# Expert outputs of a routed layer: weighted at the copy and added to the residual in DRAM by accumulating indirect DMAs, in place of stored slot rows, gathers and a sum on the engines

## Chip, cores, metric
One core of a Trainium2 chip. The metric is the device time of one execution in microseconds; a lower one is better. The engines are named as in the profile: PE (TensorE), DVE (VectorE), ACT (ScalarE), POOL (GpSimd), SP (SyncE, which here only issues DMAs).

## What is computed
One layer over 640 tokens of 1024 features (128 context tokens and 512 latent tokens): a state-space and pooling mixer with a residual, then a layer of 16 experts of which every token uses 2, a residual, and a last norm. The change concerns the end of it. `c` is the modulation vector (one for context tokens, one for latent tokens), so `gate2` has two values, each a row of 1024.

```python
h2 = rmsnorm(x, norm2_w) * (1.0 + scale2) + shift2
# routed_moe: t = h2 as (tokens, 1024), two experts per token, gates that sum to 1
g = jnp.einsum("td,edf->tef", t, w_gate)
u = jnp.einsum("td,edf->tef", t, w_up)
a = jax.nn.silu(g) * u * combine[..., None].astype(g.dtype)
out = jnp.einsum("tef,efd->td", a, w_down)
x = x + gate2 * out
y = rmsnorm(x, final_norm_w)
```

So y needs, for each token, two expert rows, each times its gate, their sum times `gate2`, plus the residual `x`. All is float32.

## The kernel before
The program is written out by hand for each engine, with semaphores between them. Up to the routing: projections, convolution, scan, output projection. The output projection runs over five tiles of 128 tokens; for each, DVE finishes the residual `x1[:, j, :]`, forms `h2`, PE turns it for the router, and ACT stores `h2` to `h2_dram` (L1148).

Routing (L1762 to L1829, DVE): counts, ranks and a slot for each of the 1280 (token, expert) pairs. Slots stand in tiles of 128, and a tile consists of up to four units of 32 slots; an expert has room for 2 to 5 units by its rank in the number of tokens (`RANK_UNITS`), experts run in `RUN_ORDER`. `TILES` lists the tiles (17 with the loop's), `UNITS` the 47 units that are unrolled; the last expert's four units are in a device loop whose count depends on the data (once here), 51 units in all. One matrix product (L861) turns the slot numbers into `token_of`, the token in each slot; `UNFILLED` slot rows of `slot_out` are cleared by POOL early on (L1344).

Expert stage, for each unit v (32 tokens): PE computes gate and up products with the tokens as the stationary operand, four column groups side by side on 128 partitions (`gate_up`, L882), ACT applies silu, DVE multiplies (`activate`, L1841), PE turns the result (L887), and computes the down product for the unit before (`down`, L895) into `psb[6 + v % 2]`: partition 32 g + t holds columns 256 g to 256 g + 255 of token t. DVE copies it to `yo` (`copy_out`, L1844); ACT stores a tile's units from there to `slot_out` in four DMAs (`store`, L1187). Before a tile's first copy into a `yo` buffer DVE waits for the store of the tile two before, `s_yst`. PE waits for `s_yo` of unit v - 2 before it writes a bank anew. POOL gathers the token rows of tile q from `h2_dram` by indirect DMA (L1376) when PE has turned tile q - 2 (`s_xtp`). SP loads the expert weights, six blocks of 1 MB each, into 16 slots, each when PE has finished with what was in it.

End: when all stores have landed, POOL issues ten indirect gathers, two for each of the five token tiles (L1401); ACT multiplies the first by its gate (`weigh`, L1243), DVE adds the second times its gate (`mix`, L1892), POOL or DVE multiplies by the `gate2` row (L1409, L1900), DVE adds to `x1` (`residual`, L1901), ACT squares and sums (L1251), DVE scales (`final_norm`, L1909), SP stores y (L504).

## Time and profile before

| | us |
|---|---|
| median of 3 runs | 986.18 (985.52 to 986.61) |
| the profiled execution | 986.62 |
| its span, first to last instruction | 984.40 |
| PE busy | 858.6 (87% of the span) |
| DVE busy | 368.0 (37%) |
| ACT busy | 166.6 (17%) |
| POOL busy | 221.8 (23%) |
| mean granted TensorE clock | 0.947 of full speed |

The profiled execution is one of the program's executions; what it took beyond its span (2.2 us) lies before the first and after the last instruction. Busy time doesn't count waiting, nor the issuing of DMAs. A busy engine is no bound by itself: what counts is which wait ends last in a stage, and so the rows below go stage by stage. The landing time of a DMA is counted from the start of its issue.

### The profile page before, as it was taken

What the parts mean: (1) busy time and instruction counts of PE and PEld (TensorE: products, weight loads), DVE (VectorE), ACT (ScalarE), POOL (GpSimd) and SP (SyncE); (2) the same over time, 40 slices, a digit from 0 to 9 for tenths busy, and PEclk for the clock granted to TensorE, in tenths of its full rate; (3) what the DMA queues carried; (4) which work ended last, traced back from release to release, by engine and by line L of the source; (5) the groups of instructions that cost most, each with busy time, mean ns of one, the idle gap of its engine ahead of it and who ended that gap; (6) DMA issues with size and microseconds to landing.
All of it is one profiled execution on the core that took longest, in us unless ns stands there. A gap on an engine that the chain in (4) does not pass through costs nothing.

```text
span 984.4 us, 18375 instructions
## 1 busy us (share of the span) xinstructions
PE 858.6 (87%) x7969; PEld 491.2 (50%) x7969; DVE 368.0 (37%) x651; ACT 166.6 (17%) x367; POOL 221.8 (23%) x255
## 2 busy tenths in 40 slices
PE   1899999999899999999999972499998999999900
PEld 1655555555545555554445542255555555555500
DVE  1431004543683799873223527011111111111128
ACT  4121001121312222220000210011111111111123
POOL 0169999400233333320000000100000000000062
PEclk9999999999999999999999985699999999999965
DMA  9932755950310000295000011989989999998262
GB/s 357 414 137 95 311 194 188 351 216 7 123 42 0 1 1 1 94 371 200 21 22 21 21 62 46 380 334 357 362 308 418 336 390 399 388 406 311 82 234 107
DMA packets 39551, 199.61 MB, mean 203 GB/s; under 512 B 4720, under 2 KB 13872, under 8 KB 22320
## 3 DMA queue, kind: packets, MB, share of 16 engines
q1 hardware_dynamic: 22032, 162.82, 42.1%
q0 software_dynamic: 6224, 22.55, 6.5%
q10 hardware_dynamic: 11216, 13.08, 4.0%
q8 instruction: 63, 1.03, 0.4%
q14 instruction: 16, 0.13, 0.0%
HBM read 176.37 MB, written 22.05 MB: 202 GB/s over the span
## 4 chain that ended last, share of the span: by engine, by line
PE 55%; DVE 11%; DMA 3%; issue 2%; POOL 1%; ACT 1%; ACTq 0%; POOLq 0%; DVEq 0%
PE bank L882 18%; PE bank L782 13%; PE bank L895 8%; PE bank L646 6%; DMA slot_out<-yT 2%; PE bank L872 2%; PE bank L887 1%; DVE ex L1559 1%; PE bank L684 1%; DVE xs L1612 1%; DVE ex L1892 1%; DMA yT<-h_dram,token_of 1%; PE bank L835 1%; POOL ex L1367 1%; DVE ex L1575 1%
## 5 line engine op out<-in xcount | busy, mean ns | idle before, releaser
L574 PE MATMUL bank<-hT,ring 128*128 128x512 f32 (+1 forms) x640 | 180.7, 442 | 1.5 <-DMA ring<-w_ring 1.5
L574 PEld LDWEIGHTS bank<-hT,ring 128*128 128x128 f32 x640 | 96.6, 194 | 73.5 <-issue 71.0
L1376 POOL DMA_INDIRECT yT<-h_dram,token_of x17 | 16.6, 979 | 423.6 <-PE bank L872 236.4
L1841 DVE TENSOR_TENSOR bcT<-bcT,bank 128x128 f32<-128x128 f32 x51 | 14.6, 287 | 176.3 <-ACT bcT L1182 176.3
L646 PE MATMUL bank<-ring,hT 128*128 128x512 f32 x160 | 75.2, 604 | 4.5 <-DVE ex L1583 2.2
L882 PE MATMUL bank<-ex,yT 128*32 128x256 f32 x1216 | 74.7, 388 | 0.8 <-DVE yT L1837 0.8
L882 PE MATMUL bank<-ring,yT 128*32 128x256 f32 x1248 | 75.1, 381 | 0.0
L782 PE MATMUL bank<-ring,yT 128*128 128x512 f32 x160 | 70.2, 593 | 0.8 <-DVE yT L1621 0.8
L1367 POOL TENSOR_TENSOR ex<-ex,dts 128x512 f32<-128x512 f32 x40 | 44.3, 1108 | 99.9 <-ACT ex L1116 99.7
L882 PEld LDWEIGHTS bank<-ex,yT 128*32 128x32 f32 x1216 | 37.5, 112 | 27.3 <-issue 2.4
L882 PEld LDWEIGHTS bank<-ring,yT 128*32 128x32 f32 x1248 | 37.9, 110 | 25.4 <-issue 0.3
L782 PEld LDWEIGHTS bank<-ring,yT 128*128 128x128 f32 x160 | 30.3, 190 | 38.8 <-issue 37.8
L646 PEld LDWEIGHTS bank<-ring,hT 128*128 128x128 f32 x160 | 28.2, 190 | 31.6 <-issue 25.9
L1575 DVE TENSOR_TENSOR ex<-ex,gT 128x512 f32<-128x512 f32 x40 | 31.9, 797 | 24.3 <-POOL ex L1367 24.3
L895 PE MATMUL bank<-ex,bcT 128*32 128x256 f32 x640 | 38.2, 379 | 0.0
L1116 ACT ACTIVATE ex<-bank 128x512 f32<-128x512 f32 x40 | 23.9, 597 | 83.5 <-PE bank L733 83.4
L1179 ACT ACTIVATE bcT<-bank 128x128 f32<-128x128 f32 x51 | 14.2, 277 | 139.0 <-PE bank L887 139.0
L1746 DVE COPY bcT<-bank 128x512 f32<-128x512 f32 x10 | 6.9, 692 | 78.2 <-PE bank L782 78.2
L782 PE MATMUL bank<-ring,uT 128*128 128x512 f32 x80 | 36.1, 597 | 0.0
L782 PE MATMUL bank<-hT,uT 128*128 128x512 f32 x80 | 35.3, 594 | 0.8 <-DVE bcT L1600 0.8
L1351 POOL TENSOR_TENSOR ex<-xs,dts 128x1024 f32<-128x1024 f32 x8 | 15.1, 1901 | 87.4 <-DVE xs L1500 70.0
L1512 DVE SCALAR_TENSOR_TENSOR ex<-ex,vec 128x643 f32<-128x643 f32 x36 | 33.0, 916 | 1.3
(286 smaller groups left out, 1185.2 us busy)
## 6 DMA issues: line engine op xcount, KB each, us to landing
ex<-w_exp SPq DMA_DIRECT2D x36, 1024.0 KB, 11.8
ring<-w_exp SPq DMA_DIRECT2D x36, 1024.0 KB, 12.6
ring<-w_ring SPq DMA_DIRECT2D x13, 2048.0 KB, 10.5
yT<-w_late SPq DMA_DIRECT2D x16, 1024.0 KB, 6.5
hT<-w_exp SPq DMA_DIRECT2D x12, 1024.0 KB, 13.7
uT<-w_exp SPq DMA_DIRECT2D x12, 1024.0 KB, 15.6
slot_out<-ex POOLq DMA_DIRECT2D x13, 512.0 KB, 16.6
ex<-x SPq DMA_DIRECT2D x5, 512.0 KB, 8.0
```

Source lines behind the costliest of these rows:

```text
L574: mm = pe.matmul(o, w[:, k, (f % 4) * P:(f % 4 + 1) * P], hT[:, k, lo:hi], start=(k == 0), stop=(k == KT - 1))
L646: mm = pe.matmul(psb[6][:, :], hT[:, k, j * P:(j + 1) * P], w[:, k, :], start=(k == 0), stop=(k == KT - 1), skip_group_check=True)
L782: mm = pe.matmul(out_bank(j, hf_, c)[:, :], (yT, uT)[c][:, k, j * P:(j + 1) * P], w[:, k, :], start=(k == 0), stop=(k == KT - 1), skip_gro ...
L872: mm = pe.transpose(psb[2 + k // 4][:, (k % 4) * P:(k % 4) * P + rows], xg[b][0:rows, k * P:(k + 1) * P], ident[0:rows, 0:rows])
L882: mm = pe.matmul(psb[v % 2][g * TU:(g + 1) * TU, 0:256], xgT[b][:, k, u * TU:(u + 1) * TU], w[:, kk, g, :], start=(k == 0), stop=(k == KT ...
L895: mm = pe.matmul(psb[6 + v % 2][g * TU:(g + 1) * TU, 0:256], aT[v % 2][:, fb * TU:(fb + 1) * TU], w[:, kk, g * 256:(g + 1) * 256], start=( ...
L1116: act.activation(wbuf(i)[:, :, :, :], psb[4 + i % 2][:, :].rearrange("p (h d t) -> p h d t", h=2, d=2), ACT.Exp).then_inc(s_ex, 1)
L1351: return pool.tensor_tensor(out.rearrange("p (h d) -> p h d", d=HD), x_.rearrange("p (h d) -> p h d", d=HD), factors.unsqueeze(2).to_broad ...
L1367: pool.tensor_tensor(wbuf(i)[:, :, :, :], wbuf(i)[:, :, :, :], dt_h.unsqueeze(3).to_broadcast([P, 2, 2, P]), ALU.mult).then_inc(s_wd, 1)
L1376: pool.indirect_dma_start(xg[b][0:size * TU, :], None, h2_dram, bass.IndirectOffsetOnAxis(ap=numbers, axis=0), bounds_check=TOK - 1, oob_i ...
L1512: ins = stt(cacc[f % 2], xpad[f % 2][:, q:q + 643], wq, cacc[f % 2], ALU.mult, ALU.add)
L1575: step(tt(w.rearrange("p h d t -> p (h d) t"), w.rearrange("p h d t -> p (h d) t"), gT[:, j, hh // HG, :].unsqueeze(1).to_broadcast([P, 4, ...
```

## The change
Each unit's output leaves the bank already multiplied by what it counts for in the sum, and is added to the token's row of the residual in DRAM.

- The residual `x1` is stored to `x2_dram` beside `h2` (ACT), with 128 more rows, cleared once, for unfilled slots.
- The product that gave `token_of` gives the gate of each slot too (60 columns for 30). Unfilled slots now get the token numbers 640 to 767, so that the token gather leaves them out and the add falls on the spare rows. 16 small products spread token and gate over the partitions as `yo` has them; six DVE steps make `rows_of` (the quarter rows, token times 4 plus group), `w_ctx` and `w_lat` (the gate where the token is a context or a latent one, else zero).
- For each unit DVE forms `weight_q` = `gate2` of the context times `w_ctx` + `gate2` of the latents times `w_lat` (two instructions over 256 columns) and multiplies the bank by it on the way to `yo` (four buffers of one unit).
- POOL adds the unit to `x2_dram` by one indirect accumulating DMA of 128 rows of 256 elements. It waits for the add before to have landed, since two units can hold the same token. DVE waits for the add of unit v - 4 before it writes the buffer again. The token gather of tile q + 2 is issued at the first unit of tile q, between two adds.
- At the end SP waits for all adds, loads the five tiles with plain DMAs, ACT squares, DVE scales in place, SP stores. The ten gathers and `weigh`, `mix`, the `gate2` products, `residual` are gone.
- In the device loop POOL copies the loop's indices and weights (`idx`, `here`) after the adds so far have landed, and DVE waits for them after the loop's first activation.

```diff
-        slot_out = nc.dram_tensor("slot_out", [SLOTS, D], F32).ap()
+        x2_dram = nc.dram_tensor("x2_dram", [TOK + P, D], F32).ap()
...
+        s_acc = sem("residual_stored")
+        s_g2 = sem("gate2_rows_loaded")
+        s_rep = sem("slot_values_spread")
+        s_slot = sem("slot_weights_ready")
+        s_here = sem("loop_slot_values_ready")
+        s_sc = sem("expert_outputs_added")
+        s_wq = sem("output_weights_ready")
+        s_x2 = [sem(f"final_sum_{j}_loaded") for j in range(NJ)]
...
-        yo = [t.rearrange("p (u c) -> p u c", u=4) for t in (zf[:, 4 * D:5 * D], bf_[:, 0:D])]
+        yo = [zf[:, 4 * D + i * 256:4 * D + (i + 1) * 256] for i in range(YB)]
+        g2q = bf_[:, 0:512].rearrange("p (c n) -> p c n", c=2)
+        per_slot = bf_[:, 512:512 + 2 * MAX_TILES]
+        weight_q = bf_[:, 640:896]
...
+        rows_of = bf_[:, 1792:1792 + 4 * MAX_TILES].bitcast(I32)
+        w_ctx = bf_[:, 1912:1912 + 4 * MAX_TILES]
+        w_lat = bf_[:, 2032:2032 + 4 * MAX_TILES]
+        slot_tmp = bf_[:, 2152:2152 + 8 * MAX_TILES].rearrange("p (u n t) -> p u n t", u=4, n=2)
+        here = bf_[:, 2400:2408].rearrange("p (n u) -> p n u", n=2)
+        fnrow = gtf[:, 0:D]
...
+            sp.wait_ge(s_sc, k_loop * 64 + 16 * NV)
+            for j in range(NJ):
+                sp.dma_start(x1[:, j, :], x2_dram[j * P:(j + 1) * P, :]).then_inc(s_x2[j], 16)
             for j in range(NJ):
                 sp.wait_ge(s_fo, j + 1)
-                sp.dma_start(y_out[j * P:(j + 1) * P, :], fout[j % 2]).then_inc(s_ost[j % 2], 16)
+                sp.dma_start(y_out[j * P:(j + 1) * P, :], x1[:, j, :]).then_inc(s_ost[j % 2], 16)
...
-                mm = pe.matmul(psb[5][:, 0:MAX_TILES], at_pos[:, i, :], in_tile[:, i, :],
+                mm = pe.matmul(psb[5][:, 0:2 * MAX_TILES], at_pos[:, i, :], in_tile[:, i, :, :],
...
+            for u in range(4):
+                for g in range(AG):
+                    mm = pe.matmul(psb[5][g * TU:(g + 1) * TU, 256 + u * 64:256 + u * 64 + 2 * MAX_TILES],
+                                   ident[:, u * TU:(u + 1) * TU], per_slot, start=True, stop=True)
+            mm.then_inc(s_rep, 1)
...
+                act.dma_start(x2_dram[j * P:(j + 1) * P, :], x1[:, j, :]).then_inc(s_acc, 16)
...
+            for g in range(AG):
+                act.dma_start(g2q[g * TU:(g + 1) * TU, :, :], ada_rows[3:4, :, g * 256:(g + 1) * 256].to_broadcast(
+                    [TU, 2, 256])).then_inc(s_g2, 16)
...
-            def store(rows, b, size):
-
-                for g in range(AG):
-                    act.dma_start(slot_out[rows, g * 256:(g + 1) * 256].rearrange("(u t) c -> t u c", t=TU),
-                                  yo[b][g * TU:(g + 1) * TU, 0:size, :]).then_inc(s_yst[b], 16)
...
-            def weigh(j):
-                act.wait_ge(s_yg[j], 32)
-                ya = ygb[:, 2 * j, :]
-                act.activation(ya, ya, ACT.Copy, scale=gate[:, j:j + 1]).then_inc(s_ya, 1)
-
-            for j in range(NJ - 1):
-                weigh(j)
             for j in range(NJ):
-                if j == 1:
-                    weigh(NJ - 1)
-                act.wait_ge(s_fin, j + 1)
+                act.wait_ge(s_x2[j], 16)
...
-            for lo, hi in UNFILLED:
-                pool.dma_start(slot_out[lo:hi, :], zero_f[0:hi - lo, :]).then_inc(s_zero, 16)
+            pool.dma_start(x2_dram[TOK:TOK + P, :], zero_f).then_inc(s_zero, 16)
...
-            for q, (t, size) in enumerate(TILES):
-                if q >= 2:
-                    pool.wait_ge(s_xtp, q - 1)
+            x2_parts = x2_dram.rearrange("r (g n) -> (r g) n", g=AG)
+
+            def add_rows(numbers, b):
+
+                pool.indirect_dma_start(x2_parts, bass.IndirectOffsetOnAxis(ap=numbers, axis=0), yo[b], None,
+                                        bounds_check=(TOK + P) * AG - 1, oob_is_err=True,
+                                        compute_op=ALU.add).then_inc(s_sc, 16)
+
+            def gather_tile(q):
+                t, size = TILES[q]
                 gather(token_of[0:size * TU, t:t + 1], q % 2, size)
+
+            gather_tile(0)
+            gather_tile(1)
+            pool.wait_ge(s_acc, 16 * NJ)
+            pool.wait_ge(s_zero, 16)
+            pool.wait_ge(s_slot, 1)
+            for v, (n, q, u) in enumerate(UNITS):
+                if u == 0 and q + 2 <= NQT:
+                    pool.wait_ge(s_xtp, q + 1)
+                    gather_tile(q + 2)
+                pool.wait_ge(s_yo, v + 1)
+                if v >= 1:
+                    pool.wait_ge(s_sc, 16 * v)
+                c = TILES[q][0] * 4 + u
+                add_rows(rows_of[:, c:c + 1], v % YB)
             LB = NQT % 2
             with pool.Fori(0, k_loop) as i:
                 pool.wait_ge(s_xg[LB], i * 16 + 16 * (NQT // 2 + 1))
+                pool.wait_ge(s_sc, i * 64 + 16 * NV)
                 pool.sem_inc(s_begun, 1)
-                pool.tensor_copy(idx[:, 0:1], token_of[:, bass.ds(i + (TILES[NQT][0] + 1), 1)]).then_inc(s_idx, 1)
-                pool.wait_ge(s_idx, i + 1)
+                pool.tensor_copy(idx[:, 0:1], token_of[:, bass.ds(i + (TILES[NQT][0] + 1), 1)])
+                pool.tensor_copy(idx[:, 1:5], rows_of[:, bass.ds(i * 4 + TILES[NQT][0] * 4, 4)])
+                pool.wait_ge(s_yo, i * 4 + NV)
+                pool.sem_inc(s_begun, 1)
+                pool.tensor_copy(here[:, 0, :], w_ctx[:, bass.ds(i * 4 + TILES[NQT][0] * 4, 4)])
+                pool.tensor_copy(here[:, 1, :], w_lat[:, bass.ds(i * 4 + TILES[NQT][0] * 4, 4)]).then_inc(s_here, 1)
+                pool.wait_ge(s_here, i + 1)
                 pool.wait_ge(s_xtp, i + (NQT + 1))
                 pool.sem_inc(s_begun, 1)
                 gather(idx[:, 0:1], LB, 4)
-
-            pool.wait_ge(s_yst[LB], k_loop * 64 + 64 * (NQT // 2))
-            pool.wait_ge(s_yst[1 - LB], 64 * (NQT - NQT // 2))
-            pool.sem_inc(s_begun, 1)
-            for j in range(NJ):
-                for a in range(2):
-                    n = 2 * j + a
-                    pool.indirect_dma_start(ygb[:, n, :], None, slot_out,
-                                            bass.IndirectOffsetOnAxis(ap=ri[:, 40 + a * NJ + j:41 + a * NJ + j], axis=0),
-                                            bounds_check=SLOTS - 1, oob_is_err=False).then_inc(s_yg[j], 16)
-
-            pool.wait_ge(s_row2, 32)
-            for j in range(NJ - 1):
-                pool.wait_ge(s_mix, j + 1)
-                yb = ygb[:, 2 * j + 1, :]
-                pool.tensor_tensor(yb, yb, g2row[:, min(j, 1), :], ALU.mult).then_inc(s_gm, 1)
+                for w in range(4):
+                    v = NV + w
+                    pool.wait_ge(s_yo, i * 4 + (v + 1))
+                    pool.wait_ge(s_sc, i * 64 + 16 * v)
+                    pool.sem_inc(s_begun, 1)
+                    add_rows(idx[:, 1 + w:2 + w], v % YB)
...
+            inside, code = new(2 * NJ, MAX_TILES), new(2 * NJ)
+            step(tt(inside, reached[:, :, 0:MAX_TILES], reached[:, :, 1:MAX_TILES + 1], ALU.subtract))
+            step(tt(code, cst[:, C_TOKEN:C_TOKEN + 2 * NJ], pos, ALU.subtract))
             tt(at_pos, over(pos, P), across(cst[:, C_POS:C_POS + P], 2 * NJ), ALU.is_equal)
-            step(tt(in_tile, in_tile, over(cst[:, C_TOKEN:C_TOKEN + 2 * NJ], MAX_TILES), ALU.mult))
+            tt(in_tile[:, :, 1, :], inside, over(gate[:, :], MAX_TILES), ALU.mult)
+            step(tt(in_tile[:, :, 0, :], inside, over(code, MAX_TILES), ALU.mult))
...
             dve.sem_inc(s_pos, 1)
-            dve.tensor_copy(ri[:, 40:40 + 2 * NJ], place)
...
-            dve.tensor_copy(token_of[:, 0:MAX_TILES], psb[5][:, 0:MAX_TILES]).then_inc(s_rt, 1)
+            step(ts(per_slot[:, 0:MAX_TILES], psb[5][:, 0:MAX_TILES], cst[:, C_TOKEN:C_TOKEN + 1], 2.0 * TOK,
+                    ALU.add, ALU.add))
+            dve.tensor_copy(per_slot[:, MAX_TILES:2 * MAX_TILES], psb[5][:, MAX_TILES:2 * MAX_TILES])
+            dve.tensor_copy(token_of[:, 0:MAX_TILES], per_slot[:, 0:MAX_TILES]).then_inc(s_rt, 1)
...
-            def copy_out(v, b, u):
-                dve.tensor_copy(yo[b][:, u, :], psb[6 + v % 2][:, 0:256]).then_inc(s_yo, 1)
+            def weigh(done, ctx_col, lat_col):
+
+                ts(weight_q, g2q[:, 0, :], ctx_col, None, ALU.mult).then_inc(s_wq, 1)
+                dve.wait_ge(s_wq, done + 1)
+                stt(weight_q, g2q[:, 1, :], lat_col, weight_q, ALU.mult, ALU.add).then_inc(s_wq, 1)
+                dve.wait_ge(s_wq, done + 2)
+
+            def copy_out(v):
+                tt(yo[v % YB], psb[6 + v % 2][:, 0:256], weight_q, ALU.mult).then_inc(s_yo, 1)
 
             def unit_out(v):
                 n, q, u = UNITS[v]
+                c = TILES[q][0] * 4 + u
+                if v >= 1:
+                    dve.wait_ge(s_yo, v)
+                weigh(2 * v, w_ctx[:, c:c + 1], w_lat[:, c:c + 1])
                 dve.wait_ge(s_dn, v + 1)
-                if u == 0 and q >= 2:
-                    dve.wait_ge(s_yst[q % 2], 64 * (q // 2))
-                copy_out(v, q % 2, u)
-
+                if v >= YB:
+                    dve.wait_ge(s_sc, 16 * (v - YB + 1))
+                copy_out(v)
+
+            dve.wait_ge(s_rep, 1)
+            step(dve.tensor_copy(slot_tmp, psb[5][:, 256:512].rearrange("p (u n) -> p u n", u=4)[
+                :, :, 0:2 * MAX_TILES].rearrange("p u (n t) -> p u n t", n=2)))
+
+            def by_unit(ap):
+                return ap.rearrange("p (t u) -> p u t", u=4)
+
+            tokens, gates = slot_tmp[:, :, 0, :], slot_tmp[:, :, 1, :]
+            step(ts(by_unit(w_ctx), tokens, float(CTX), None, ALU.is_lt))
+            step(tt(by_unit(w_ctx), by_unit(w_ctx), gates, ALU.mult))
+            tt(by_unit(w_lat), gates, by_unit(w_ctx), ALU.subtract)
+            step(ts(tokens, tokens, float(AG), cst[:, C_GROUP:C_GROUP + 1], ALU.mult, ALU.add))
+            dve.tensor_copy(by_unit(rows_of), tokens).then_inc(s_slot, 1)
+            dve.wait_ge(s_slot, 1)
+            dve.wait_ge(s_g2, 16 * AG)
...
+                    if w == 0:
+                        dve.wait_ge(s_here, i + 1)
                     if w >= 1:
+                        dve.wait_ge(s_yo, i * 4 + (v - 1))
+                        weigh(i * 8 + 2 * (v - 1), here[:, 0, w - 1:w], here[:, 1, w - 1:w])
                         dve.wait_ge(s_dn, i * 4 + v)
-                        if w == 1:
-                            dve.wait_ge(s_yst[LB], i * 64 + 64 * (NQT // 2))
-                        copy_out(v - 1, LB, w - 1)
+                        dve.wait_ge(s_sc, i * 64 + 16 * (v - YB))
+                        copy_out(v - 1)
...
+                dve.wait_ge(s_yo, i * 4 + (NV + 3))
+                weigh(i * 8 + 2 * (NV + 3), here[:, 0, 3:4], here[:, 1, 3:4])
                 dve.wait_ge(s_dn, i * 4 + (NV + 4))
-                copy_out(NV + 3, LB, 3)
-
-
-            dve.wait_ge(s_row2, 32)
+                dve.wait_ge(s_sc, i * 64 + 16 * (NV + 4 - YB))
+                copy_out(NV + 3)
...
-            def mix(j):
-
-                dve.wait_ge(s_ya, j + 1)
-                ya = ygb[:, 2 * j, :]
-                yb = ygb[:, 2 * j + 1, :]
-                stt(yb, yb, gate[:, NJ + j:NJ + j + 1], ya, ALU.mult, ALU.add).then_inc(s_mix, 1)
-
-            def residual(j):
-                yb = ygb[:, 2 * j + 1, :]
-                if j < NJ - 1:
-                    dve.wait_ge(s_gm, j + 1)
-                else:
-                    dve.wait_ge(s_mix, NJ)
-                    step(tt(yb, yb, g2row[:, 1, :], ALU.mult))
-                tt(x1[:, j, :], x1[:, j, :], yb, ALU.add).then_inc(s_fin, 1)
 
             def final_norm(j):
                 dve.wait_ge(s_rs, 3 + NJ + j)
                 r = stat[:, j:j + 1]
                 step(dve.reciprocal(r, r))
-                if j >= 2:
-                    dve.wait_ge(s_ost[j % 2], 16 * (j // 2))
-                stt(fout[j % 2], x1[:, j, :], r, fnrow, ALU.mult, ALU.mult).then_inc(s_fo, 1)
+                stt(x1[:, j, :], x1[:, j, :], r, fnrow, ALU.mult, ALU.mult).then_inc(s_fo, 1)
...
             for j in range(NJ):
-                mix(j)
-                if j >= 2:
-                    residual(j - 2)
-                if j >= 3:
-                    final_norm(j - 3)
-            residual(NJ - 2)
-            final_norm(NJ - 3)
-            residual(NJ - 1)
-            final_norm(NJ - 2)
-            final_norm(NJ - 1)
+                final_norm(j)
```

## Rows read from the trace of the kernel before

**Rows 1.** The page: PE and DMA in 40 slices of 24.6 us, tenths.
```profile
PE   1899999999899999999999972499998999999900
...
DMA  9932755950310000295000011989989999998262
```

**Rows 2.** Table of stretches: a middle part of the expert stage, and the tail.
```profile
core 0: us, PE busy (x) PEld busy (x) DVE busy (x) ACT busy (x) POOL busy (x), PEclk, DMA share, GB/s
765.00:830.00 65.00, 65.00 (x1103) 36.99 (x1099) 9.83 (x26) 7.96 (x26) 3.82 (x4) 1.00 0.98 369
937.00:984.40 47.40, 0.00 (x0) 0.00 (x0) 28.07 (x22) 14.34 (x22) 21.75 (x14) 0.54 0.48 177
```

**Rows 3.** Timeline of DVE (start, us): first and last of 51 output copies.
```profile
640.79 0.42 DVE L1844 COPY yT<-bank 128x256 f32<-128x256 f32 x1 [1.13 <-PE bank L895]
...
936.64 0.42 DVE L1844 COPY yT<-bank 128x256 f32<-128x256 f32 x1 [2.13 <-PE bank L895]
```

**Rows 4.** List of waits, 641 to 937: total us, times, longest.
```profile
DVE yT L1844 <- PE bank L895: 28.0, 24, 2.1
...
DVE yT L1844 <- DMA slot_out<-yT: 16.8, 2, 10.6
...
DVE bcT L1844 <- DMA slot_out<-bcT: 12.0, 2, 6.1
...
PE bank L887 <- DVE bcT L1841: 2.9, 1, 2.9
```

**Rows 5.** DMA queues, 641 to 937: weights (q1), ACT's stores (q10); packets, MB, share.
```profile
q1 hardware_dynamic: 11826, 86.05, 73.0%
q10 hardware_dynamic: 7328, 7.74, 8.2%
```

**Rows 6.** Chain of waits and timeline of POOL: last store landed, first gather of the tail.
```profile
938.78 2.10 DMA slot_out<-yT
...
941.78 1.00 POOL L1401 DMA_INDIRECT ex<-slot_out,ri  x1 [35.59 <-DMA slot_out<-yT]
```

**Rows 7.** A 512 KB store alone (page, KB and landing us), and the last tile's end.
```profile
h_dram<-hT ACTq DMA_DIRECT2D x3, 512.0 KB, 2.6
...
978.38 1.06 ACT L1251 ACTIVATE yT<-xs 128x1024 f32<-128x1024 f32 x1 [2.31 <-DVE xs L1901]
...
980.09 1.28 DVE L1909 SCALAR_TENSOR_TENSOR ring<-xs,stat,ring 128x1024 f32<-128x1024 f32 x1
```

**Rows 8.** Timeline from the slot product to the first token turn.
```profile
610.22 0.46 DVE L1813 TENSOR_TENSOR yT<-yT,cst 128x300 f32<-128x300 f32 x1
...
610.79 4.47 PE L861 MATMUL bank<-yT 128*128 128x30 f32 x20 [11.99 <-DVEq L1814]
...
615.30 0.19 DVE L1829 CAST token_of<-bank 128x30 int32<-128x30 f32 x1 [1.76 <-PE bank L861]
617.20 1.10 POOL L1376 DMA_INDIRECT yT<-h_dram,token_of  x1 [186.94 <-issue]
...
626.85 1.97 PE L872 MATMUL bank<-cst,yT 128*128 128x128 f32 x8 [11.58 <-DMA yT<-h_dram,token_of]
```

**Rows 9.** Gathers' landing: at 688.9 (32 rows), 647.9 (64), 742.9, 724.2, 941.8 (128).
```profile
yT<-h_dram,token_of POOLq DMA_INDIRECT x1, 6.4
...
yT<-h_dram,token_of POOLq DMA_INDIRECT x1, 7.9
...
yT<-h_dram,token_of POOLq DMA_INDIRECT x1, 9.5
...
yT<-h_dram,token_of POOLq DMA_INDIRECT x1, 5.0
...
ex<-slot_out,ri POOLq DMA_INDIRECT x1, 4.3
```

**Rows 10.** Stores of a tile (four DMAs, 1 KB packets): at 785, and at 913.
```profile
slot_out<-bcT ACTq DMA_DIRECT2D x4, 128.0 KB, 12.2
...
slot_out<-bcT ACTq DMA_DIRECT2D x4, 96.0 KB, 2.0
```

More of the change, by code:

```diff
@@ L65 @@
 MAX_TILES = MAIN_TILES + OVERFLOW
-SLOTS = MAX_TILES * P
 def moe_tiles():
@@ L86 @@
 LOOP_SLOT = 6 * (E - 1) % NSLOT
-UNFILLED = [(t * P + size * TU, (t + 1) * P) for t, size in TILES if size < 4]
-UNFILLED += [(t * P, (t + 1) * P) for t in range(MAIN_TILES, MAX_TILES)]
 FIRST_V = [next((v for v in range(NV) if UNITS[v][0] == n), NV) for n in range(E)]
@@ L101 @@
 C_P16, C_P4, C_ITEM, C_STEP, C_TOKEN, C_START, C_POS = 512, 528, 532, 548, 553, 563, 594
-C_STACK, C_KEY, C_TAB = 722, 754, 770
-C_ALL = 818
+C_STACK, C_KEY, C_TAB, C_GROUP = 722, 754, 770, 818
+C_ALL = 819
+YB = 4
 B_STRICT, B_MASK, B_STACK, B_ALL = 0, 128, 384, 416
@@ L354, in trunk_kernel @@
         s_yo = sem("expert_outputs_copied")
-        s_yst = [sem(f"expert_outputs_stored_{i}") for i in range(2)]
-        s_yg = [sem(f"expert_rows_gathered_{j}") for j in range(NJ)]
-        s_ya = sem("first_rows_weighted")
-        s_mix = sem("expert_rows_mixed")
-        s_gm = sem("mixed_rows_gated")
-        s_fin = sem("final_sum_ready")
+        s_acc = sem("residual_stored")
[6 more added lines that the diff above has]
+        s_x2 = [sem(f"final_sum_{j}_loaded") for j in range(NJ)]
         s_fss = sem("final_squares_summed")
@@ L1204, in _ @@
                 silu_gate(v)
-                if v >= 2 and UNITS[v - 2][2] == TILES[UNITS[v - 2][1]][1] - 1:
-                    qs = UNITS[v - 2][1]
-                    t, size = TILES[qs]
-                    act.wait_ge(s_yo, v - 1)
-                    store(slice(t * P, t * P + size * TU), qs % 2, size)
             act.wait_ge(s_at, NV)
@@ L1212, in _ @@
             copy_act(NV - 1)
-            act.wait_ge(s_yo, NV)
-            t, size = TILES[NQT - 1]
-            store(slice(t * P, t * P + size * TU), (NQT - 1) % 2, size)
-            act.dma_start(fnrow, fnorm.to_broadcast([P, D])).then_inc(s_fn, 16)
-            act.dma_start(g2row, ada_rows[3:4].to_broadcast([P, 2, D])).then_inc(s_row2, 16)
             LB = NQT % 2
```

20 lines of the change are left out of this document (7 added, 13 removed).

## Prediction

> **What bounds the kernel now.** I read the slices of the page first [rows 1]: PE is nearly full from slice 2 to slice 38 except in slices 24 to 26 (the routing), and the DMA engines are nearly full from slice 26 to 37. The table of stretches [rows 2] shows the expert stage as full on both: PE busy 65.0 of 65.0 us at full clock and the DMA engines 0.98 busy at 765 to 830, then no PE at all after 937, with DVE busy 28.07 of 47.4 us. So two stages matter: 51 expert units paced by PE, and a tail of 47 us that belongs to the combination of the rows.
> The unit pace is read from the first and the last copy of an expert output out of the bank [rows 3]: they start at 640.79 and 936.64, 50 units apart, 5.9 us each. The list of waits [rows 4] says who holds these copies: mostly PE's down products, and in four places the stores of `slot_out` (16.8 and 12.0 us), which held a buffer. PE lost only 2.9 us by that [rows 4], since the banks and activations are doubled. The DMA queues [rows 5] show what fills the engines: the weight queue takes 73.0% of 296 us, the stores 8.2%.
>
> **The tail, removed.** After the last store has landed the old kernel issues ten indirect gathers, 1.3 us apart, weighs, mixes, gates and adds them (chain from 941.78 to 981.4), all of it gone. New tail, from the moment the last add has landed: 0.9 us until the next queue has issued (as from the landed store at 940.88 to the gather at 941.78 [rows 6]), then five plain 512 KB loads; one such transfer alone lands in 2.6 us [rows 7], the other four follow at about 1.3 us each (512 KB at some 400 GB/s), together 8.7. The last tile is then squared, rooted, inverted and scaled, 978.38 to 981.37, 3.0 us [rows 7], and from there to the end of the span it is 3.0 us as now. Sum 14.7. If the last add landed 4 us after the last copy, the tail would be 19 us instead of 47: 28 us gained.
>
> **Preparation.** Two vector steps more ahead of the slot product (0.46 us is the row of the like 300-element product [rows 8]), one more after it, and twice the columns of a product whose 20 instructions take 4.47 us with 30 columns [rows 8]; bounds 0.6 and 2, I take 1.0, since that product's time is nearly that of its weight loads. The spreading of the slot values over the partitions (32 matmul instructions at the 0.22 us of that row, 7 us at most, then six vector steps below 0.3 us) lies in the wait for the first gather, from 615.5 to 626.85 [rows 8]; it costs nothing, and 2 us if it is 4 us longer than I think, because DVE's next work is at 628.85. The five extra stores of `x1` and the four loads of the gate rows sit on ACT's queue in the out-projection stage at 0.33 us each; the DMA engines are idle there (0 or 1 tenth in slices 20 to 25 [rows 1]): zero, at worst 1 us. One zero store in place of 24: in the old trace no engine's idle time ends with one of them; zero.
> **DVE in the units.** Two more instructions of 256 elements, near the 0.42 us of the copy [rows 3], stand between the activation and the wait for the down product. DVE is idle there for 28.0 us in 24 cases, 1.1 us each [rows 4]: 0.9 us fits, by little; zero, and at most 0.3 us in units where it doesn't. The `slot_out` stalls go, PE gets its 2.9 us back, if nothing takes their place. ACT's four store issues for each tile go too; ACT waits for PE anyway, so that gains nothing.
>
> **The adds, which decide.** POOL issues one indirect accumulating DMA for each unit (128 rows of 1 KB), and each waits until the one before has landed. Queued behind that wait on POOL are the token gathers; through the four buffers DVE waits for the add of four units ago, and PE's banks for DVE. So the expert stage runs at the slower of 5.9 us and the full cycle of one add: landing, plus 0.9 us from a landing to the next start [rows 6]. Nothing before accumulates, so I bound it from neighbours.
> With the weight stream running, gathers of 32, 64 and 128 rows (4 KB each) land in 6.4, 7.9 and 9.5 us [rows 9]: with 16 engines that is 2, 4 and 8 rows for each, so 5.4 us whatever the size and 0.52 for each row. Smaller packets are cheaper: four stores of 128 KB in 1 KB packets, 32 for each engine, land in 12.2 us beside the weights [rows 10], 0.37 each. An add beside the weights is then 5.4 + 8 x 0.37 = 8.4, its cycle 9.3 us. Without the stream the 128-row gather takes 5.0 or 4.3 us [rows 9]; less 1.0 for three quarters of the bytes, 3.3, cycle 4.2 us.
> The stream needs 73.0% of 296 us for the 43 units that it accompanies, 5.0 us of each. At a pace P a share 5.0/P of the adds meets it: P = 4.2 + 5.1 x 5.0/P, P = 7.6 us. Low bound: an add costs what the 32-row gather of the same bytes does (6.4) and, alone, what a store does (2.0 [rows 10]): P = 6.4. High bound: reading the old row takes a second turn at the engines, 16 x 0.37: 11.3 beside the stream, 3.8 alone, P = 8.9.
> The Trainium skill ("DMA: Bandwidth & Descriptors", section "Anatomy of one DMA — SWDGE (gpsimd) path") fits a GpSimd DMA as 2.0 us plus bytes over 436e3, which for 128 KB is an estimate of 2.3 us; by it the adds would hide behind PE and the second case below would hold. The gathers beside the weights took 6.4 to 9.5 us where the fit gives 2.3 to 3.2, so I go by the rows.
>
> **The sum.** First output ready at 641.2 + 1.0 = 642.2. 42 adds at 7.6: 319.2, to 961.4. The stream has then ended; five adds at 4.2, 21.0. At the loop's entry DVE waits for values that POOL copies only after add 46 has landed: about 3.5 us (0.9 to start, four small copies, the two weighing steps), then three units at 5.9 (17.7) and the last add, 4.2: 25.4. Last add landed at 1007.8; tail 14.7; span 1022.5; outside the span 2.2 (986.62 for the profiled execution, 984.40 its span), in all 1024.7. The profiled execution is 0.4 above the median, within the rounding: **1025**.
>
> **Rivals.**
> B, the adds hide (faster). If a cycle stays under 5.9 us, PE sets the pace: last copy at 936.6 - 2.9 + 1.0, 3 more at the loop's entry, 0.4 for the copy, add 4.2, tail 14.7, 2.2 outside: 959. For it: the add moves a quarter of a gather's bytes, stores alone land in 2.0 us, four buffers even out bursts, and the 8.2% of the store queue disappears. Against: even the 32-row gather took 6.4 us beside the stream, over 5.9 before the 0.9 is added, and the stream fills most of the time. The low bound P = 6.4 gives 642.2 + 268.8, then 38.6 and 16.9: 967, so that it belongs here. The break-even is P = 6.7.
> C, an accumulated row takes two turns (slower still): P = 8.9: 642.2 + 373.8, then 49.4, then 16.9: 1082. For it: the old row has to be read before the sum is written, traffic that no store has. Against it: the 4 KB rows of the gathers cost only 0.52 us each against 0.37 for 1 KB, so most of a turn is waiting for the weights' packets and not own traffic; if reading and writing share a turn, C falls.
> D, the rows of one add are accumulated one after another, each by a round trip of the 2.0 us that a whole store takes alone: cycle 17 us, beyond 1400 us. Rows of a gather follow each other at 0.52 us even beside the stream [rows 9], so it is remote.
>
> **How the numbers follow.** Main case 0.50 (1010 to 1045 by 7.2 to 8.1 us), B 0.27, C 0.18, D 0.05. A measurement of this kernel can tell 0.2% (2 us) from no change. Faster is B, 0.27; within 0.2% only where the pace hits 6.7, 0.02; slower 0.71. Range: from B's low end with a shorter tail, 955, to above C, 1100. The two signs together hold nearly all, and the main case's own range is 1010 to 1045.
>
> **What would show it.** In the changed trace: the adds' landing time (8.4 beside the stream, 3.3 alone); DVE's multiply held by a DMA and not by PE; PE with idle time in each unit and 7.6 us between output copies; the DMA share of the expert stage near 0.7 instead of 0.97; the loads' first landing some 3 us after the last add, and 15 us from last add to the end. If DVE still waits for PE's down products, B holds and my contended price is wrong. If the pace is 9 us or more with adds landing in over 10, the accumulating itself is dear (C). If the time at 642 is later than 644, the preparation was mis-sized.

## The result and the profile after

The changed kernel takes 1044.12 us (median, 1040.2 to 1050.3) against 986.39 us before in the same comparison: a ratio of 1.059, 95% interval 1.054 to 1.065. The profiled execution took 1045.97 us, its span is 1044.1.

| | before | after |
|---|---|---|
| profiled span, us | 984.4 | 1044.1 |
| slot numbers turned into tokens (cast of `token_of`) | 615.3 | 615.3 |
| first output leaves its bank | 640.8 | 642.5 |
| last output leaves its bank | 936.6 | 1022.9 |
| us for each of the 50 units between | 5.92 | 7.61 |
| from the last output's copy to the end of the span | 47.8 | 21.2 |

The tail gave back 26.5 us, the expert stage lost 84.5, and its first output came 1.7 us later: 59.7 us between the two spans. The slices of the page (24.6 us before, 26.1 us now) show a full PE until the routing and a patchy one behind it, where [rows 1] had nines. DMA is patchy too.

```profile
PE   2899999998999999999999329986839977779961
...
DMA  9924655013100002941111448987577998785726
```

The table of stretches, over the whole expert stage (us; busy us of PE, PE's loads, DVE, ACT, POOL; granted clock, DMA share, GB/s), before and after:

```profile
641.00:937.00 296.00, 291.56 (x4918) 165.79 (x4910) 44.31 (x117) 35.72 (x116) 14.77 (x16) 1.00 0.88 339
```

```profile
641.00:1024.00 383.00, 310.94 (x4950) 173.15 (x4938) 84.37 (x220) 37.15 (x118) 94.86 (x69) 0.90 0.75 253
```

PE was busy 292 of 296 us and is now busy 311 of 383; the DMA engines went from 0.88 to 0.75 of the stage (the 0.98 of [rows 2] is of a middle part). No engine is full any longer, which points at a latency. The granted clock of the stage fell from 1.00 to 0.90. Behind a wait of 16.1 us for tokens it is 0.50 (the lower of the clock's two levels, 1.2 GHz against 2.4) from 782.4 to 786, and 0.99 from 786.3 on; PE's 32 products take 3.64 us at the one and 1.93 at the other:

```profile
780.47 1.97 PE L880 MATMUL bank<-cst,yT 128*128 128x128 f32 x8 [16.06 <-DMA yT<-h_dram,token_of]
782.37 3.64 PE L890 MATMUL bank<-uT,yT 128*32 128x256 f32 x32
...
786.34 1.93 PE L890 MATMUL bank<-ex,yT 128*32 128x256 f32 x32
```

Such stretches are where PE's extra busy time comes from. They follow the idling, and the chain below gives them a small part of the loss.

The list of waits from 630 on names the latency (total us, times, longest):

```profile
POOL x_dram L1374 <- DMA x_dram<-yT,bcT: 194.9, 36, 10.6
...
POOL x_dram L1374 <- DVE yT L1863: 93.0, 13, 12.6
...
PE bank L880 <- DMA yT<-h_dram,token_of: 59.7, 8, 16.1
...
DVE yT L1863 <- DMA x_dram<-yT,bcT: 32.5, 11, 8.6
...
DVE yT L1863 <- PE bank L903: 16.7, 38, 1.5
```

POOL waits for its own add before it issues the next, 36 times. PE waits for token gathers and DVE for adds. Before, PE waited for no gather from 641 to 937, and DVE for DMAs only in the four cases of the old stores [rows 4]. Of the chain of waits from 640 to the end these adds are 75.2%; PE's two product lines carry 6.4% together:

```profile
by line: DMA x_dram<-yT,bcT 75.2%; issue 8.5%; PE bank L890 4.2%; PE bank L903 2.2%; DMA x_dram<-yT,idx 1.8%; DVE xs L1934 1.6%; DMA yT<-h_dram,token_of 1.1%; DVE yT L1863 1.0%; DMA xs<-x_dram 0.9%; PE bank L880 0.5%; POOL x_dram L1374 0.4%
```

POOL's own timeline shows the cycle in its two lengths (start, us):

```profile
905.13 1.57 POOL L1374 DMA_INDIRECT x_dram<-yT,bcT  x1 [6.00 <-DMA x_dram<-yT,bcT]
915.14 1.56 POOL L1374 DMA_INDIRECT x_dram<-yT,bcT  x1 [8.44 <-DMA x_dram<-yT,bcT]
925.66 1.55 POOL L1374 DMA_INDIRECT x_dram<-yT,bcT  x1 [8.96 <-DMA x_dram<-yT,bcT]
927.51 1.02 POOL L1365 DMA_INDIRECT yT<-h_dram,token_of  x1 [0.30 <-issue]
936.36 1.57 POOL L1374 DMA_INDIRECT x_dram<-yT,bcT  x1 [7.83 <-DVE yT L1863]
940.96 1.56 POOL L1374 DMA_INDIRECT x_dram<-yT,bcT  x1 [3.04 <-DMA x_dram<-yT,bcT]
```

The add of 925.66 landed after 9.9 us and that of 936.36 after 3.8 us (DMA issues of a stretch that holds only that one):

```profile
x_dram<-yT,bcT POOLq DMA_INDIRECT x1, 9.9
...
x_dram<-yT,bcT POOLq DMA_INDIRECT x1, 3.8
```

Taken one by one, 25 of the 51 adds land in 7.0 to 11.3 us (mean 9.2) and 26 in 3.6 to 5.4 us (mean 3.9). The gather of 927.51 is issued only after the add ahead of it on POOL's queue, and that one only after its predecessor has landed: this is how PE comes to wait for tokens.

The end (POOL, SP, ACT, DVE): last add, the loads, first square, last scaling.

```profile
1025.04 1.55 POOL L1374 DMA_INDIRECT x_dram<-yT,idx  x1 [3.09 <-DMA x_dram<-yT,idx]
1028.67 2.54 SPq L509 DMA_DIRECT2D xs<-x_dram  x5
...
1032.43 1.06 ACT L1241 ACTIVATE yT<-xs 128x1024 f32<-128x1024 f32 x1 [10.26 <-DMA xs<-x_dram]
...
1039.78 1.28 DVE L1934 SCALAR_TENSOR_TENSOR xs<-xs,stat,gT 128x1024 f32<-128x1024 f32 x1
```

### The profile page after: what moved, and what is told of

Same layout as the page of the kernel before. It is cut to its first block, busy times and chain, and to the rows that moved or that the text cites. A ratio compares the mean times of both kernels' runs of the same rounds, so it can differ in the third digit from the quotient of the medians.

```text
span 1044.1 us, 18637 instructions
## 1 busy us (share of the span) xinstructions
PE 876.9 (84%) x8001; PEld 497.6 (48%) x8001; DVE 390.0 (37%) x751; ACT 160.4 (15%) x362; POOL 268.6 (26%) x272
## 4 chain that ended last, share of the span: by engine, by line
DMA 32%; PE 28%; DVE 9%; issue 4%; POOL 1%; ACT 1%; POOLq 0%; ACTq 0%; DVEq 0%
DMA x_dram<-yT,bcT 29%; PE bank L790 13%; PE bank L654 6%; PE bank L890 3%; DMA yT<-h_dram,token_of 1%; DVE ex L1566 1%; PE bank L692 1%; DVE xs L1619 1%; PE bank L903 1%; PE bank L843 1%; POOL ex L1356 1%; DVE ex L1582 1%; PE bank L756 1%; DMA x_dram<-yT,idx 1%; DVE xs L1934 1%
## 5 line engine op out<-in xcount | busy, mean ns | idle before, releaser
L1374 POOL DMA_INDIRECT x_dram<-yT,bcT x47 | 73.8, 1571 | 280.1 <-DMA x_dram<-yT,bcT 194.9
L1853 DVE TENSOR_TENSOR bcT<-bcT,bank 128x128 f32<-128x128 f32 x51 | 14.7, 288 | 207.7 <-ACT bcT L1201 191.8
L890 PE MATMUL bank<-ring,yT 128*32 128x256 f32 x1248 | 80.2, 400 | 0.0
L880 PE MATMUL bank<-cst,yT 128*128 128x128 f32 (+3 forms) x144 | 21.5, 306 | 69.5 <-DMA yT<-h_dram,token_of 69.5
L654 PE MATMUL bank<-ring,hT 128*128 128x512 f32 x160 | 75.2, 604 | 4.5 <-DVE ex L1590 2.2
L890 PE MATMUL bank<-ex,yT 128*32 128x256 f32 x1216 | 77.3, 399 | 0.9 <-DVE yT L1849 0.9
L1365 POOL DMA_INDIRECT yT<-h_dram,token_of x17 | 17.5, 1030 | 203.0 <-issue 192.5
L880 PEld LDWEIGHTS bank<-cst,yT 128*128 128x128 f32 (+3 forms) x144 | 17.2, 172 | 77.3 <-DMA yT<-h_dram,token_of 74.0
L1863 DVE TENSOR_TENSOR yT<-bank,bcT 128x256 f32<-128x256 f32 x51 | 21.7, 425 | 49.5 <-DMA x_dram<-yT,bcT 32.5
```

What stands on the lines that cost most here:

```text
L654: mm = pe.matmul(psb[6][:, :], hT[:, k, j * P:(j + 1) * P], w[:, k, :], start=(k == 0), stop=(k == KT - 1), skip_group_check=True)
L880: mm = pe.transpose(psb[2 + k // 4][:, (k % 4) * P:(k % 4) * P + rows], xg[b][0:rows, k * P:(k + 1) * P], ident[0:rows, 0:rows])
L890: mm = pe.matmul(psb[v % 2][g * TU:(g + 1) * TU, 0:256], xgT[b][:, k, u * TU:(u + 1) * TU], w[:, kk, g, :], start=(k == 0), stop=(k == KT ...
L1365: pool.indirect_dma_start(xg[b][0:size * TU, :], None, h2_dram, bass.IndirectOffsetOnAxis(ap=numbers, axis=0), bounds_check=TOK - 1, oob_i ...
L1374: pool.indirect_dma_start(x2_parts, bass.IndirectOffsetOnAxis(ap=numbers, axis=0), yo[b], None, bounds_check=(TOK + P) * AG - 1, oob_is_er ...
L1863: tt(yo[v % YB], psb[6 + v % 2][:, 0:256], weight_q, ALU.mult).then_inc(s_yo, 1)
```

## The experiments

Theory 1: the adds form a serial chain, and the weight stream beside it makes one add long. Theory 2: accumulating is dear in itself, with or without the stream. Theory 3: the token gathers, stuck on POOL's queue behind waiting adds, starve PE. All ratios are against the kernel before, run beside.

### 1. Plain stores in place of adds

```diff
-                                        bounds_check=(TOK + P) * AG - 1, oob_is_err=True,
-                                        compute_op=ALU.add).then_inc(s_sc, 16)
+                                        bounds_check=(TOK + P) * AG - 1, oob_is_err=True).then_inc(s_sc, 16)
```

> The changed kernel with the adds turned into plain indirect stores of the same 128 rows to the same addresses, everything else kept, each still waiting for the one before. What is left out: the rows overwrite each other instead of being summed, so the sum isn't computed. Theory 1 (the adds are a serial chain, and what makes one long is the weight stream beside it; accumulating itself is cheap): the cycle stays near 9.5 us beside the stream and falls from 4.6 to about 4.0 us alone, the whole to 1015 to 1040 us. Theory 2 (accumulating itself is dear): the store lands 3 us sooner beside the stream, the cycle comes under PE's 5.9 us, the whole near 965 us.

Measured: 983.3 us, ratio 0.995 (0.992 to 0.997). It lies between what the two theories said, and both were wrong in part. The waits (total us, times, longest) and the landings (min, median, max) of the stores:

```profile
POOL x_dram L1374 <- DMA x_dram<-yT,bcT: 210.9, 43, 7.7
...
DMA to landing us min/median/max: 2.4/6.0/7.9
```

The chain is still a chain (43 waits, a store every 6.5 us over the unrolled units, over PE's 5.9), but a link is shorter: 2.4 us alone, where an add took 3.9 on average, and 6.5 on average beside the stream (35 stores of 4.6 us and more), where an add took 9.2. So 61 of the 1044 us come with the accumulating. The DMA queues from 641 to 1030 say what differs. POOL's queue (packets, MB, share) in the changed kernel, and then with plain stores:

```profile
q0 software_dynamic: 8992, 10.78, 16.6%
```

```profile
q0 software_dynamic: 4096, 10.78, 7.7%
```

The same bytes; the 4896 packets more are 96 for each of the 51 units. A stretch that holds one add alone (1025.0 to 1028.6) has 144 packets, and one that holds one store alone (937.8 to 940.8) has 48; in both 16 are smaller than 512 B and the rest carries the 128 KB.

```profile
q0 software_dynamic: 144, 0.13, 30.2%
```

```profile
q0 software_dynamic: 48, 0.13, 12.3%
```

So an add goes out as 128 packets of 1 KB, 8 for each of the 16 engines, a plain store to the same rows as 32 of 4 KB, 2 for each engine.

### 2. A quarter of the weight stream

```diff
+                    cols = 2048 if m < NSLOT else 512
-                    sp.dma_start(slots_[m % NSLOT], w_exp[e, c]).then_inc(s_ch[m % NSLOT], 16)
+                    sp.dma_start(slots_[m % NSLOT][:, 0:cols], w_exp[e, c][:, 0:cols]).then_inc(s_ch[m % NSLOT], 16)
```

(The six loads of the device loop likewise.)

> The changed kernel with every expert weight block after the first sixteen loaded to a quarter only (512 of 2048 columns; the rest keeps older data, so later experts compute with wrong weights). The engines' work is the same. Theory 1: adds meet the stream a quarter as often, their mean cycle falls to about 5.3 us, under PE's 5.9; PE paces the stage and the whole is 958 to 975 us. Theory 2 (accumulating is dear by itself): landings stay long, the whole stays above 1025 us. Theory 3 (late token gathers starve PE): the gathers are quicker too, so it says 960 to 1000 and is told apart by the next two runs.

Measured: 959.4 us, ratio 0.972 (0.970 to 0.975), as theory 1 said. With accumulation kept whole, the adds now wait for outputs and hardly for each other:

```profile
POOL x_dram L1375 <- DVE yT L1864: 168.9, 41, 11.3
...
POOL x_dram L1375 <- DMA x_dram<-yT,bcT: 21.2, 5, 5.1
```

```profile
DMA to landing us min/median/max: 3.5/3.9/5.9
```

So accumulating outruns PE's 5.9 us only beside the full stream: alone it costs 1.4 us more than a store, and that stays hidden. Theory 2 by itself falls; what stands is that both are needed. (The token gathers too are quicker here; experiments 3 and 4 tell the two apart.)

### 3. Two sums in DRAM

```diff
+        y2_dram = nc.dram_tensor("y2_dram", [TOK + P, D], F32).ap()
...
-                pool.indirect_dma_start(x2_parts, ...
+                pool.indirect_dma_start(parts[b % 2], ...
...
-                if v >= 1:
-                    pool.wait_ge(s_sc, 16 * v)
+                if v >= 2:
+                    pool.wait_ge(s_sc[v % 2], 16 * (v // 2))
...
+            def join(j):
+                dve.wait_ge(s_x2[j], 32)
+                tt(x1[:, j, :], x1[:, j, :], ex[:, j * D:(j + 1) * D], ALU.add).then_inc(s_silz, 1)
```

(Semaphores for each of the two, and six stores that clear the second buffer, go with it.)

> The changed kernel with two sums in DRAM: even units are added to the residual, odd ones to a second, cleared buffer, so that each add waits only for the one two units before; at the end both are loaded and DVE adds them. It computes the same. Theory 1: two adds overlap, so the pace of the chain is at most half of 9.5 us, under PE's 5.9; DVE's wait for adds vanishes; the last copy comes at about 940 us, the tail is 6 us longer (five more loads, five adds of 1.21 us); the whole 965 to 980 us, below the kernel before. Theory 2b (the adds are limited by the DMA engines' own throughput on accumulated rows, not by their latency): overlapping brings nothing, the whole stays near 1045.

Measured: 977.7 us, ratio 0.990 (0.988 to 0.993): 1% faster than the kernel before. Nothing of the traffic went, only the waiting for one another; so the loss was latency and not throughput. DVE's waits for adds are gone from the list; two waits of PE for tokens are left, one of them at the start of the stage, as before [rows 8]:

```profile
PE bank L883 <- DMA yT<-h_dram,token_of: 19.4, 2, 10.0
```

### 4. Gathers ahead of the adds' waits

```diff
+LEAD = 3
...
-                if u == 0 and q + 2 <= NQT:
-                    pool.wait_ge(s_xtp, q + 1)
-                    gather_tile(q + 2)
+                for qa in range(NQT):
+                    if ahead[qa] == v and qa + 2 <= NQT:
+                        pool.wait_ge(s_xtp, qa + 1)
+                        gather_tile(qa + 2)
```

(`ahead[q]` is the first unit of tile q, less 3.)

> The changed kernel with each token gather on POOL's queue moved three units earlier, ahead of the waits of three adds. It computes the same. Theory 1: the chain of adds alone sets the pace; PE's waits for gathers (59.7 us) turn into waits of DVE for adds, the whole falls by less than 15 us, to 1030 to 1044 us. Theory 3 (the gathers that stand behind the adds' waits starve PE, and that is the loss): the 59.7 us come back, the whole falls to about 985 to 995 us.

Measured: 1041.0 us (1039.9 to 1042.2), ratio 1.055 (1.052 to 1.058); the difference from the changed kernel is within the spread of both. The idle time changed its name and not its size: PE's waits for gathers all but went, and DVE took them over.

```profile
DVE yT L1867 <- DMA x_dram<-yT,bcT: 167.0, 32, 8.8
...
PEld bank L880 <- DMA yT<-h_dram,token_of: 64.0, 9, 16.5
```

The second row is the changed kernel's for comparison; with the gathers ahead, it is this:

```profile
PEld bank L881 <- DMA yT<-h_dram,token_of: 18.9, 2, 10.2
```

Theory 3 falls as the account of the loss with one sum. The gathers aren't quite free there, though: from the first add's issue to the last it is 370.9 us here and 381.3 in the changed kernel, and most of that is one wait of POOL that is gone (below). The profiled execution began its expert stage 3.4 us later than the changed kernel's (cast of `token_of` at 618.7 against 615.3), by something in front of the stage: these starts lie between 613.7 and 619.1 in the traces, so one trace's end can't tell a few us.

### 5. Two sums and gathers ahead

Both edits above together.

> The two sums in DRAM (even units to the residual, odd ones to a second buffer) together with the token gathers three units earlier on POOL's queue. It computes the same. With two sums PE waits little for gathers already, so if the adds are hidden this changes nothing: 972 to 980 us, within 0.5% of the two sums alone. If the gathers behind the adds' waits still cost, it falls below 970 us.

Measured: 965.7 us, ratio 0.978 (0.976 to 0.980). This is the best kernel found, 2.2% below the kernel before and 7.5% below the change. The expectation of no change was wrong by some 10 us: once the adds aren't the bound, the second late gather (9.4 of the 19.4 us above) is real time on PE. In its trace PE waits for tokens once, 10.2 us at the start, and is busy 290 of 297 us:

```profile
PE bank L884 <- DMA yT<-h_dram,token_of: 10.2, 1, 10.2
```

```profile
647.00:944.00 297.00, 290.45 (x4898) 165.17 (x4890) 82.37 (x216) 37.21 (x118) 95.73 (x70) 1.00 0.92 323
944.00:967.80 23.80, 0.00 (x0) 0.00 (x0) 12.89 (x15) 7.22 (x15) 0.00 (x0) 0.50 0.88 330
```

Its adds land no sooner than before (median 9.4 us, two of them in flight). POOL still waits for one seven times (37.6 us in all) and DVE four times (2.0 us); PE doesn't.

### 6. The weights in packets of half the size

```diff
+HALVES = (slice(0, 1024), slice(1024, 2048))
...
-                    sp.dma_start(slots_[m % NSLOT], w_exp[e, c]).then_inc(s_ch[m % NSLOT], 16)
+                    for h in HALVES:
+                        sp.dma_start(slots_[m % NSLOT][:, h], w_exp[e, c][:, h]).then_inc(s_ch[m % NSLOT], 16)
```

(All weight loads so; PE waits for 32 in place of 16.)

> The changed kernel (one sum) with every 1 MB weight block loaded as two DMAs of 4 KB rows in place of one of 8 KB rows: the same bytes, packets of half the size. It computes the same. Theory A (a row of an add waits for one weight packet, whatever its size): 8 rows for each engine wait 0.15 us less each, an add beside the stream lands at about 8 in place of 9.2 us, the pace falls by 0.4 to 0.6 us a unit and the whole to 1010 to 1028 us. Theory B (what delays an add is the bytes that stand in the engines ahead of it, or the number of its own packets at the memory): no change beyond 6 us.

Measured: 1027.3 us, ratio 1.040 (1.037 to 1.044), 17 us below the change, within what theory A said. The weight queue has twice the packets for its bytes (641 to 930), and the adds beside it (27 of 51 over 6.5 us) land in 8.1 us on average in place of 9.2:

```profile
q1 hardware_dynamic: 21817, 79.41, 73.4%
...
DMA to landing us min/median/max: 3.7/6.6/9.7
```

### 7. Plain stores and halved weight packets

The edits of 1 and 6 together.

> Two edits together: the adds are plain indirect stores (as in the first run; rows overwrite each other, so the sum isn't computed), and the weights come in 4 KB rows in place of 8 KB. The traces so far: an add is 128 packets of 1 KB, 8 for each engine, and the halved weight rows made it land 1.1 us sooner beside the stream; a plain store went out in 4 KB packets, 2 for each engine. Theory A (a packet of the kernel's waits for one weight packet): a plain store gains only 2 x 0.15 = 0.3 us by the halving, so the time is within 5 us of the first run's 983 us. Theory B (what is gained by the halving lies before the first packet, in what is already in the engines): the store gains about 1 us too, the pace comes to PE's 5.9 us and the time to 965 to 975 us.

Measured: 978.1 us, ratio 0.993 (0.990 to 0.996): 5 us below experiment 1, with overlapping intervals. Stores beside the stream (again 35 of 4.6 us and more) took 6.3 us on average, against 6.5. Halving the weight packets took 1.1 us from an add with 8 packets on each engine and 0.2 us from a store with 2. That goes by the number of the transfer's own packets: 0.14 and 0.1 us for each. The weight queue's rows say the same of one packet: 0.29 us before (16 engines, 73.0% of 296 us, 11826 packets [rows 5]) and 0.16 halved (73.4% of 289 us, 21817 packets). Theory A stands against B, which asked for about 1 us from the stores too; each mean is of one trace, and the stores' 0.2 us by itself is within their scatter.

The Trainium skill ("DMA: Bandwidth & Descriptors", section "Queues, rings and completion order") says that an engine goes round its queues packet by packet. What the halving changed agrees: each packet of an add or a store waits for about one weight packet. That isn't all that the stream costs. Of an add's 5.3 us beside it (9.2 less 3.9), eight waits of 0.29 are 2.3, and of a store's 4.1 us (6.5 less 2.4) two are 0.6. The 3.0 and 3.5 us left are much the same for both, whatever the number of packets; no run shows what they are.

### 8. A row of its own for each pair

```diff
-        x2_dram = nc.dram_tensor("x2_dram", [TOK + P, D], F32).ap()
+        y_dram = nc.dram_tensor("y_dram", [2 * TOK, D], F32).ap()
...
-                                        bounds_check=(TOK + P) * AG - 1, oob_is_err=True,
-                                        compute_op=ALU.add).then_inc(s_sc, 16)
+                                        bounds_check=2 * TOK * AG - 1, oob_is_err=False).then_inc(s_sc[b], 16)
...
-                if v >= 1:
-                    pool.wait_ge(s_sc, 16 * v)
```

> A rebuilt combination that computes the same: each (token, expert) pair has a row of its own in a DRAM buffer of 1280 rows; a unit is stored there, weighted, by a plain indirect DMA that waits for no other store, unfilled slots are left out; the residual stays on the chip. At the end ten plain 512 KB loads and DVE adds two rows to the residual (POOL joins the two rows of tiles 1 and 3). Theory 1 with cheap plain stores: no store is waited for, PE paces the stage, last copy at 938 to 942 us, the tail is 25 to 30 us (DVE about 17 us of adds and scaling after the first loads): 968 to 978 us. If unordered stores beside the stream still pile up behind the four buffers, DVE waits for them and it is above 985 us.

Measured: 979.8 us, ratio 0.991 (0.988 to 0.994), 2 us above the range expected. Nothing waits for a store in the unrolled units, as thought. The excess is the late second gather again (this kernel has the gathers in the changed kernel's place; PE waited 17.6 us in two waits, 10.7 of them at the start), which puts the last copy at 947.9 in place of 942 or sooner, and the tail: 32.3 us from the last store's issue to the end of the span. There, DVE's addition took 3.24 us beside one of POOL's, and 1.23 us otherwise:

```profile
964.77 3.21 POOL L1418 TENSOR_TENSOR ex<-ex 128x1024 f32<-128x1024 f32 x1 [2.77 <-DMA ex<-y_dram]
965.82 3.24 DVE L1949 TENSOR_TENSOR xs<-xs,ex 128x1024 f32<-128x1024 f32 x1
...
970.37 1.22 DVE L1949 TENSOR_TENSOR xs<-xs,ex 128x1024 f32<-128x1024 f32 x1
```

### 9. Two small edits on the best kernel

Halved weight packets on the two sums:

> The two sums with gathers ahead (965.7 us) and the weights in 4 KB rows. It computes the same. If the adds are hidden now, shorter landings bring nothing in the stage: 962 to 968 us. It would be slower, by over 3 us, if PE comes to wait for weights, since 4 KB packets move them less well.

Measured: 967.7 us (963.5 to 970.1), ratio 0.982 (0.978 to 0.985), no difference from 965.7. As expected, a shorter landing is worth nothing to measure once PE doesn't wait for it.

The loop's weights copied before the wait for all adds (two `tensor_copy` lines moved up in POOL's loop):

> The two sums with gathers ahead, and at the device loop's entry POOL copies the loop's weights as soon as the last unit before it is copied out, in place of after all adds have landed. It computes the same. DVE then doesn't wait for the adds there: 2 to 4 us less at the loop's entry, 961 to 965 us; no change if PE's next activation wasn't held by it.

Measured: 966.5 us (965.1 to 967.6), ratio 0.979 (0.976 to 0.982): no gain. The expected 961 to 965 us didn't come; by the expectation's other branch PE's next activation wasn't held by that wait.

## Why the prediction was right

The forecast was 1025 us, slower than before; measured were 1044, at the upper end of the main case's own 1010 to 1045. Point by point:

**The deciding step held.** A cycle of one add, landing plus the way back to the next issue, sets the pace where it exceeds PE's 5.9 us, and it does so because of the weight stream. Taking three quarters of the stream away gave 959.4 us, and the case in which the adds hide had been priced at 959. Letting two adds overlap gave most of that relief in the stage: the last add is issued at 948.4, against 937.9 with a quarter of the stream and 1025.0 in the changed kernel.

**The terms of the sum**, in spans:

| term | forecast | measured |
|---|---|---|
| first output ready | 642.2 | 642.9; first add issued 643.7 |
| 42 adds with the stream | 319.2 (7.6 each) | 339.9 (8.1 each), to 983.6 |
| the rest of the adds | 46.4 | 45.0, to 1028.6 |
| tail | 14.7 | 15.5 |
| span | 1022.5 | 1044.1 |

Nearly all of the 21.6 us is the second row, 20.7. Its 339.9 us are 297.3 of landings, 33.7 for the way back (41 times 0.82 us), and one gap of 8.9 us, from 782.4 to 791.3. Some 12.6 of the 20.7 are therefore mis-sized landing times: alone 3.3 forecast, 3.9 measured; beside the stream 8.4 forecast, 9.2 measured. Put into the same equation (0.85 us from landing to the next start, 5.0 us of stream in each unit) they give P = 4.75 + 5.3 x 5.0/P = 8.0 us; the cycle without the one gap is 7.9. The share of long adds follows: 5.0/8.0 is 0.62, and 25 of the first 42 are 0.60 (all the long ones are among these). The other 8 us had no term at all: in that gap no add was under way and POOL waited for an output, which came late because PE had stood idle for its tokens until 780.47; their gather had stood behind the adds until 775.81.

```profile
775.81 1.08 POOL L1365 DMA_INDIRECT yT<-h_dram,token_of  x1 [0.30 <-issue]
...
791.32 1.56 POOL L1374 DMA_INDIRECT x_dram<-yT,bcT  x1 [9.87 <-DVE yT L1863]
```

**Why 8.4 came so near is luck in part.** I took packet turns of 0.37 us from stores, eight for each engine, and a fixed part of 5.4 from the gathers. Plain stores of the same rows landed at 6.5 beside the stream and not at 8.4, since they leave in 2 packets an engine; with 2 turns in place of 8 the same sum gives 6.1. The accumulating kind leaves in 8. The sum was nearly right for the operation that had these packets, and nothing in the trace of before said which of the two it would be. Nor is the split confirmed: a turn behind a weight packet came out as about 0.3 us, not 0.37, and what the fixed part consists of is open.

**Case C** (a second turn for the old row) was priced by too many turns beside the stream: it had 11.3 us there, and adds land in 9.2 on average. Its price for an add alone, 3.8, was the better one: measured 3.9, where the main case had 3.3. Alone an add takes 1.4 us more than a plain store (3.8 against 2.4), 0.56 of it in POOL's longer issue (1.55 against 0.99), which the landing time includes: the first bytes move some 2.1 us after the start of the issue, against 1.5. One after another, as case D had it, they are not.

**Covers that held.** The preparation cost 1.0 us: from the routing's first product to the cast of `token_of` 18.2 us in place of 17.2. The cast stands at 615.3 in both traces only because the routing began 1.0 us sooner after the change (597.1 against 598.1), which is within what these starts differ by from trace to trace (experiment 4). The first output came 1.7 us later for two other reasons, behind the cast: the first token turn began 0.4 us later (627.27), and PE took 8.35 us in place of 7.28 for the first 96 products, at a granted clock of 0.65 against 0.75 from 627 to 640. So the first row of the table is near by its sum and not by its terms. The spreading products and the six DVE steps ended at 619.7, before the first gather landed. The two weighing instructions take 0.35 and 0.48 us, and DVE still waits 0.4 us for PE in the mean behind them (16.7 us in 38 cases).

**What the forecast of the signs got wrong.** I expected DVE's multiply to be held by adds and PE by the banks. For the most part PE waited for gathers that stood in POOL's blocked queue. Experiment 4 shows that this made no difference beyond the spread of the times with one sum, and experiment 5 that it makes 12 us with two. The DMA share was to fall from 0.97 to near 0.7; the 0.97 was read from a middle part, and over the whole stage it went from 0.88 to 0.75.

## What to carry to other kernels

A chain of DMAs that wait for one another must be costed by its latency in the traffic that runs beside it, and the number of its own packets on each engine is part of that: here 3.9 us alone and 9.2 beside a weight stream, against 5.9 us that were free to hide it. If order is needed only among writers of the same rows, split the destination: two buffers took the chain off the path (1044 to 978 us) at the cost of clearing the second buffer, five loads and five additions. Then move whatever stands behind the waits on the same queue (978 to 966 us); while the chain bound, the same move gave 3 us, within the spread.

## What the runs showed of the hardware that I had not expected

An indirect accumulating DMA of 128 rows of 1 KB leaves as 128 packets, a plain one to the same rows as 32 packets of 4 KB; POOL needs 1.55 us for its issue and 0.99 us for the plain one. The issue and landing rows of both:

```profile
L1374 POOL DMA_INDIRECT x_dram<-yT,bcT x47: 1542/1557/1781, 643.7 to 1002.1; - x47
...
DMA to landing us min/median/max: 3.6/5.4/11.3
```

```profile
L1374 POOL DMA_INDIRECT x_dram<-yT,bcT x47: 982/987/1265, 641.5 to 941.0; - x47
```

Why the accumulating kind isn't packed isn't settled by these runs. The 2.6 us between an add and a plain store beside the stream can only be estimated in parts: the halved packets say that each turn was worth 0.14 us by half a weight packet, so about 0.3 us in full, and six more turns about 1.7 us; POOL's longer issue is 0.56. That leaves some 0.3 us for the reading of the old row and all else; no run separates these.
